# Feed-forward weights in transfers of two units, 128 rows of 16 KB, with the columns and rows that meet them reordered to match

## The diff under test

The stream in HBM stays as it was, and so does the number of bytes. Two neighbouring units of FF1 or FF2 (from FF1's third unit on, all but the last four units of the plan) are now read by one DMA of 2 MB: the two blocks are seen as 256 rows of 8 KB, and each partition takes two neighbouring rows, 16 KB that lie side by side. Such a pair goes to two neighbouring slots, (0,1), (2,3) or (4,5), and is issued when both are free; slot 6 takes none. So the partitions of a unit hold another order of the inner index, and all that meets it has to have the same one: `gate1`, `shift2`, `scale2`, `gate2` come as single transfers of 8 KB rows out of such pairs (source step 16 KB), their units are reordered in the plan, the small vectors are permuted by two new matmuls with 0/1 matrices and four VectorE copies, and `x1` and `relu` are written through strided views so that TensorE's transposes yield the wanted order. `turn_ff` and what follows it now go by pairs of relu blocks, since each transpose reads columns of both; they are placed later in the programs.

```diff
-    late = [("ada", m, t) for m in ("gate1", "shift2", "scale2") for t in range(KC)]
+    late = [("ada", m, 8 * g + KU * r + c) for m in ("gate1", "shift2", "scale2") for g in range(2) for c in range(KU)
+            for r in range(2)]
     plan.extend(ada_pair(0))
     for g in range(KC // 2):
         following = ada_pair(g + 1) if g + 1 < KC // 2 else late[0:4]
-        plan.append(following[0])
-        plan.append(("w", "KV", g))
-        plan.extend(following[1:])
+        if g + 1 < KC // 2:
+            plan.append(following[0])
+            plan.append(("w", "KV", g))
+            plan.extend(following[1:])
+        else:
+            plan.extend(following[0:2])
+            plan.append(("w", "KV", g))
+            plan.extend(following[2:])
     at = 4
-    for name, each in (("Q0", (0, 3, 0, 1)), ("Q1", (0, 1, 1, 1)), ("K1", (4, 4, 4, 4)), ("V1", (4, 4, 4, 4)),
-                       ("VG0", (0, 1, 0, 1)), ("VG1", (0, 0, 1, 0)), ("U0", (0, 1, 0, 0)), ("U1", (1, 0, 0, 0)),
+    for name, each in (("Q0", (0, 2, 0, 2)), ("Q1", (0, 2, 0, 2)), ("K1", (4, 4, 4, 4)), ("V1", (4, 4, 4, 4)),
+                       ("VG0", (0, 2, 0, 0)), ("VG1", (0, 0, 0, 0)), ("U0", (0, 2, 0, 0)), ("U1", (0, 0, 0, 0)),
                        ("OUT", (0,) + (0,) * 15)):
...
+def turned(unit):
+    return unit[1] in ("gate1", "shift2", "scale2", "gate2", "FF1", "FF2")
+def second(unit):
+    return unit[2] // KU % 2 if unit[0] == "ada" else unit[2] % 2
 def place(plan):
     free, slots = [0] * RING, []
     landed = used = 0
-    for unit in plan:
-        slot = free.index(min(free))
-        landed = max(landed, free[slot] + 1) + 1
+    for p, unit in enumerate(plan):
+        if p in JOINED:
+            slot = min((0, 2, 4), key=lambda n: max(free[n], free[n + 1]))
+            landed = max(landed, max(free[slot], free[slot + 1]) + 1) + 2
+        elif p - 1 in JOINED:
+            slot = slots[-1] + 1
+        else:
+            slot = free.index(min(free))
+            landed = max(landed, free[slot] + 1) + 1
         if unit[0] == "ada":
...
 STORED = {unit: n for n, unit in enumerate(UNITS)}
+JOINED = {p for p, unit in enumerate(PLAN) if turned(unit) and second(unit) == 0 and p < len(PLAN) - 4 and (unit[1] == "FF2" or unit[1] == "FF1" and unit[2] >= 2)}
 SLOT = place(PLAN)
-LOADS = [sum(2 if PLAN[n][1] == "KV" else 1 for n in range(p + 1) if SLOT[n] == SLOT[p]) for p in range(len(PLAN))]
+SIGNAL = [SLOT[p] - 1 if p - 1 in JOINED else SLOT[p] for p in range(len(PLAN))]
+LOADS = [sum(2 if PLAN[n][1] == "KV" else 1 for n in range(p + 1) if SIGNAL[n] == SIGNAL[p] and n - 1 not in JOINED)
+         for p in range(len(PLAN))]
...
             return made
+        def turned_cols(t, n):
+            return t[:, HALF * (n // 2):HALF * (n // 2 + 1)].rearrange("p (r c h i) -> p h r c i", r=2, c=KU, h=2)[:, n % 2]
+        def plain_cols(t, n):
+            return t[:, N * n:N * (n + 1)].rearrange("p (c i r) -> p r c i", c=KU, r=2)
...
                         sp.wait_ge(ada_summed, ada_done(*old[1:]))
+            for p, unit in enumerate(PLAN):
+                if p - 1 in JOINED:
+                    continue
+                wait_free(p)
+                if p in JOINED:
+                    wait_free(p + 1)
+                at = SLOT[p]
                 if unit[1] == "KV":
                     part = slice(HALF * (unit[2] % 2), HALF * (unit[2] % 2 + 1))
                     for hf, name in enumerate(("K0", "V0")):
-                        sp.dma_start(raw[:, SLOT[p], 2 * hf:2 * hf + 2, :],
-                                     stream[STORED["w", name, unit[2] // 2]][:, part]).then_inc(raw_in[SLOT[p]], 16)
+                        sp.dma_start(raw[:, at, 2 * hf:2 * hf + 2, :],
+                                     stream[STORED["w", name, unit[2] // 2]][:, part]).then_inc(raw_in[at], 16)
+                elif turned(unit):
+                    first = STORED[unit] - second(unit)
+                    rows = stream[first:first + 2].rearrange("u (i r) d -> (u i) r d", r=2)
+                    if p in JOINED:
+                        sp.dma_start(raw[:, at:at + 2, :, :].rearrange("p s k n -> p (s k n)"),
+                                     rows.rearrange("q r d -> q (r d)")).then_inc(raw_in[at], 16)
+                    else:
+                        sp.dma_start(raw[:, at, :, :], rows[:, second(unit), :]).then_inc(raw_in[at], 16)
                 else:
-                    sp.dma_start(raw[:, SLOT[p], :, :], stream[STORED[unit]]).then_inc(raw_in[SLOT[p]], 16)
+                    sp.dma_start(raw[:, at, :, :], stream[STORED[unit]]).then_inc(raw_in[at], 16)
                 if p == 1:
...
                 pool.wait_ge(relu_ready, n + 1)
-                pool.tensor_tensor(relu[:, n % 2, :], relu[:, n % 2, :], relu[:, n % 2, :], ALU.mult).then_inc(relu_squared, 1)
+                at = turned_cols(relu, n % 2)
+                pool.tensor_tensor(at, at, at, ALU.mult).then_inc(relu_squared, 1)
         @block.scalar
         def _(act):
             def round_unit(s, name, u):
                 w = W_OF[name, u]
-                act.wait_ge(raw_in[SLOT[s]], 16 * LOADS[s])
+                act.wait_ge(raw_in[SIGNAL[s]], 16 * LOADS[s])
                 for hf in range(2):
...
                 act.wait_ge(x1_ready, n + 1)
-                act.activation(x1_hat[:, N * n:N * (n + 1)], x1[:, N * n:N * (n + 1)], ACT.Square,
+                act.activation(plain_cols(x1_own, n), turned_cols(x1, n), ACT.Square,
                                accum_out=x1_sums[:, n:n + 1]).then_inc(x1_squared, 1)
...
                 if n >= 2:
-                    act.wait_ge(ff_turned, n - 1)
+                    act.wait_ge(ff_turned, 2 * (n // 2))
                 else:
                     act.wait_ge(h2_ready, 4)
-                act.activation(relu[:, n % 2, :], bank[4 + n % 2][:, :], ACT.Relu).then_inc(relu_ready, 1)
+                act.activation(turned_cols(relu, n % 2), plain_cols(bank[4 + n % 2], 0), ACT.Relu).then_inc(relu_ready, 1)
...
                     relu_of(u // KQ - 1)
-                if name == "FF1" and u >= 9 and u % KQ == 1:
-                    ff_highs(u // KQ - 2)
-                if (name, u) == ("FF2", 1):
-                    ff_highs(DFF // N - 2)
+                if name == "FF1" and u >= 13 and u % 8 in (5, 6):
+                    ff_highs(2 * ((u - 13) // 8) + (u - 13) % 8)
                 if (name, u) == ("FF2", 2):
                     relu_of(DFF // N - 1)
                 if (name, u) == ("FF2", 5):
+                    ff_highs(DFF // N - 2)
+                if (name, u) == ("FF2", 6):
                     ff_highs(DFF // N - 1)
...
+            def vecs_out():
+                dve.wait_ge(vecs_picked, 1)
+                for r in range(2):
+                    for h in range(2):
+                        rows = slice(P // 2 * h, P // 2 * (h + 1))
+                        dst = vecs_t[rows, :].rearrange("p (m r c) -> p m r c", r=2, c=KU)
+                        src = bank[7][rows, P * r:P * r + V_GSGU - SHIFT2].rearrange("p (m h c) -> p m h c", h=2, c=KU)
+                        dve.tensor_copy(dst[:, :, r, :], src[:, :, h, :]).then_inc(vecs_ready, 1)
             def mod2_add():
                 dve.wait_ge(ada_summed, ada_done("scale2", KC - 1))
+                dve.wait_ge(vecs_ready, 4)
                 both = slice(SHIFT2, SCALE2 + KC)
-                dve.tensor_tensor(mod[:, both], ada_sum[:, both], vecs[:, V_B + SHIFT2:V_B + SCALE2 + KC], ALU.add).then_inc(mod2_added, 1)
+                dve.tensor_tensor(mod[:, both], ada_sum[:, both], vecs_t[:, 0:2 * KC], ALU.add).then_inc(mod2_added, 1)
                 dve.wait_ge(mod2_added, 1)
                 dve.scalar_tensor_tensor(out=a2[:, :], in0=mod[:, SCALE2:SCALE2 + KC], scalar=1.0,
-                                         in1=vecs[:, V_GFFN:V_GFFN + KC], op0=ALU.add, op1=ALU.mult).then_inc(a2_ready, 1)
+                                         in1=vecs_t[:, V_GFFN - SHIFT2:V_GFFN - SHIFT2 + KC], op0=ALU.add, op1=ALU.mult).then_inc(a2_ready, 1)
             def gate_diag(i):
                 m, at, n = (("gate1", GATE1, KC), ("gate2", GATE2, KC // 2))[i]
                 dve.wait_ge(ada_summed, ada_done(m, n - 1))
-                dve.tensor_tensor(mod[:, at:at + n], ada_sum[:, at:at + n], vecs[:, V_B + at:V_B + at + n], ALU.add).then_inc(gate_added, 1)
+                dve.wait_ge(vecs_ready, 4)
+                dve.tensor_tensor(mod[:, at:at + n], ada_sum[:, at:at + n], vecs_t[:, at - SHIFT2:at - SHIFT2 + n], ALU.add).then_inc(gate_added, 1)
                 dve.wait_ge(gate_added, i + 1)
...
-                at = slice(N * n, N * (n + 1))
                 dve.wait_ge(half_used, halves_done("OUT", 2 * KQ + 2 * n + 1))
-                dve.wait_ge(gate_ready, n + 1)
+                dve.wait_ge(gate_ready, 2 * (n // 2) + 2)
                 dve.wait_ge(x_own_loaded, 16)
```

(66 more changed lines are left out.)

## What the kernel has to compute

```python
mod = c_act @ w_ada[l] + b_ada[l]
shift1, scale1, gate1, shift2, scale2, gate2 = jnp.split(mod, N_MOD, axis=-1)

h = modulate(rms_norm(x, g_mix[l]), shift1, scale1)
proj = h @ w_in[l]            # q, k, v, f_logit, u_g, v_g
...
mix = jnp.concatenate([attn, sgu], axis=-1) @ w_out[l]
x = x + gate1[:, None, :] * mix

h2 = modulate(rms_norm(x, g_ffn[l]), shift2, scale2)
ff = jnp.square(jax.nn.relu(h2 @ w_ff1[l])) @ w_ff2[l]
x = x + gate2[:, None, :] * ff
```

## Where the time went without the edit

| | |
|---|---|
| time, median of 3 runs | 797.05 us (795.33 to 797.32) |
| the profiled execution's own time | 795.12 us |
| its span, slowest core | 793.4 us |
| spans of the 8 cores | 787.7 to 793.4 us |
| PE, DVE, ACT, POOL busy | 84%, 80%, 55%, 6% of the span |
| DMA moved | 259.12 MB, mean 327 GB/s |
| chain that ended last | PE 36%, DMA 33%, DVE 20%, ACT 7% |

### Its profile

The page is one execution under the profiler, slowest core; times in us unless marked ns, Lnnn a source line. Parts: engine busy times, 40 slices in busy tenths (PEclk is TensorE's granted clock), DMA queues, the critical chain, the costliest instruction groups (busy, mean ns, idle before and its releaser), DMA issues.

```text
span 793.4 us, 7572 instructions; the slowest of 8 cores (787.7 to 793.4 us)
## 1 busy us (share of the span) xinstructions
PE 667.2 (84%) x2820; PEld 515.7 (65%) x2820; DVE 632.7 (80%) x646; ACT 434.6 (55%) x599; POOL 47.1 (6%) x38
## 2 busy tenths in 40 slices
PE   5348886879689999878789972999999999999997
PEld 2236765655466777655667762888776777767765
DVE  2769877877868988866899799887778878887876
ACT  5433223245543263254775756777677767766654
POOL 1000000000000000010000006010101111000000
PEclk9769899889789999988999985999999999999999
DMA  8999999998989999999999999999999999999992
GB/s 256 333 323 319 323 338 333 332 331 284 337 314 308 340 344 349 323 350 348 337 338 342 340 337 340 332 344 344 336 334 343 342 342 328 339 342 340 340 332 104
DMA packets 37367, 259.12 MB, mean 327 GB/s; under 512 B 4170, under 2 KB 4426, under 8 KB 6995
## 3 DMA queue, kind: packets, MB, share of 16 engines
q1 hardware_dynamic: 36900, 256.55, 96.1%
q10 hardware_dynamic: 432, 2.10, 0.7%
HBM read 258.11 MB, written 0.52 MB: 326 GB/s over the span
## 4 chain that ended last, share of the span: by engine, by line
PE 36%; DMA 33%; DVE 20%; ACT 7%; issue 2%; SPq 0%; POOL 0%; ACTq 0%; POOLq 0%
DMA raw<-in_stream 31%; PE bank L1075 11%; PE bank L1077 10%; PE bank L1076 10%; DVE w_lo L768 9%; DVE raw L776 8%; ACT w_hi L444 4%; DMA span<-in_span 2%; ACT sq L623 1%; PE bank L1285 1%; PE bank L1219 1%; PE bank L1157 1%; PE bank L1250 1%; PE bank L1269 0%; ACT xhat L452 0%
## 5 line engine op out<-in xcount | busy, mean ns | idle before, releaser
L768 DVE TENSOR_TENSOR w_lo<-raw,w_hi 128x1024 fp32r<-128x1024 f32 x304 | 360.1, 1228 | 100.5 <-ACT w_hi L444 99.0
L444 ACT ACTIVATE w_hi<-raw 128x1024 fp32r<-128x1024 f32 x304 | 304.8, 1051 | 156.1 <-DMA raw<-in_stream 151.2
L1075 PE MATMUL bank<-w_hi,h_hi 128*128 128x512 f32 x608 | 256.6, 422 | 98.4 <-DVE w_lo L768 90.9
L1076 PE MATMUL bank<-w_hi,h_lo 128*128 128x512 f32 x608 | 247.1, 406 | 0.0
L1077 PE MATMUL bank<-w_lo,h_hi 128*128 128x512 f32 x608 | 246.5, 405 | 0.0
L776 DVE SCALAR_TENSOR_TENSOR raw<-raw,c_row 128x2048 f32<-128x2048 f32 x88 | 204.2, 2335 | 19.8 <-DMA raw<-in_stream 19.5
L1075 PEld LDWEIGHTS bank<-w_hi,h_hi 128*128 128x128 f32 x608 | 120.4, 198 | 142.5 <-DVE w_lo L768 86.7
L1077 PEld LDWEIGHTS bank<-w_lo,h_hi 128*128 128x128 f32 x608 | 120.0, 197 | 27.4
L1076 PEld LDWEIGHTS bank<-w_hi,h_lo 128*128 128x128 f32 x608 | 120.9, 199 | 23.2
L1075 PE MATMUL bank<-w_hi,ff_hi 128*128 128x512 f32 x128 | 52.4, 409 | 5.3 <-DVE w_lo L768 5.2
L1077 PE MATMUL bank<-w_lo,ff_hi 128*128 128x512 f32 x128 | 50.0, 391 | 0.0
(11 more groups left out here) (147 smaller groups left out, 471.5 us busy)
## 6 DMA issues: line engine op xcount, KB each, us to landing
raw<-in_stream SPq DMA_DIRECT2D x232, 1024.0 KB, 15.8
raw<-in_stream SPq DMA_DIRECT2D x16, 512.0 KB, 15.0
x_tok<-in_x SPq DMA_DIRECT2D x4, 1024.0 KB, 11.6
x<-in_x_own ACTq DMA_DIRECT2D x1, 1024.0 KB, 19.2
ws<-in_w_s_t ACTq DMA_DIRECT2D x1, 512.0 KB, 10.1
bs<-in_b_s ACTq DMA_DIRECT2D x1, 512.0 KB, 14.0
out<-y SPq DMA_DIRECT2D x2, 256.0 KB, 8.8
vecs<-in_vecs SPq DMA_DIRECT2D x1, 65.0 KB, 19.9
```

Source lines behind the costliest of these rows:

```text
L444: act.activation(w_hi[:, half % HALVES, :, :], raw[:, SLOT[s], 2 * hf:2 * hf + 2, :], ACT.Copy).then_inc(w_rounded, 1)
L768: dve.tensor_tensor(w_lo[:, SLOT[s], 2 * hf:2 * hf + 2, :], raw[:, SLOT[s], 2 * hf:2 * hf + 2, :], w_hi[:, half % HALVES, :, :].bitcast(F3 ...
L1075: pe.matmul(dst, lhsT=hi, rhs=wh, start=start, stop=False)
L1076: pe.matmul(dst, lhsT=lo, rhs=wh, start=False, stop=False)
```

## Forecast, written ahead of the run

From 520 us on the weight stream was taken as the limit, with TensorE close behind. A faster stream (-7 us) and a shallower ring (+2 us) summed to -5 us, 792 us, range 779 to 803.

## On the chip

The edit cost 1.3% of the run time.

The changed kernel took 806.92 us (median of 4 runs, 803.88 to 809.18) against 796.19 us (4 runs, 792.28 to 797.32) of the kernel before on the same chip: a ratio of 1.0133, 95% interval 1.0094 to 1.0172. It is slower by 10.7 us; 792 us had been forecast, and the range ended at 803. On the two other chips of the experiments cores 0 to 3 have a lower granted clock and longer spans than cores 4 to 7 in nearly every execution, of the kernel before too, so the time there is that of cores 0 to 3, and the spans of cores 4 to 7 are given beside it where they tell more.

A forecast was written before the change was run, and what follows sets the result against it.

The forecast's parts named there:

- What bounds the part: From 520 us on, the weight stream limits at 332 to 343 GB/s; TensorE could follow one some 10% faster.
- The rate: Paired feed-forward units, 94.4 MB: half as many DMAs and rows twice as long give 2.5%, -7 us.
- The cost of the shallower ring: Feed-forward stream: six slots in pairs instead of seven single ones lose depth, +2 us, all at the pause before FF1.
- the pause before FF1: TensorE waits 14.3 us there and runs behind until about 545 us; full ring, a pair issued late, +2 us.
- The steady part: Steady flow with pairs: 10 us remain in flight, over the 6.2 of one pair, which suffices; no cost put down.
- Strided views, permuted vectors, two matmuls, four copies, later transposes: Work beside the feed-forward stream: strided views, two small matmuls and four copies should cost nothing that shows.
- The strongest way to the other side: Bandwidth limit unmoved by longer rows; DMA engines empty after the pause and at relu transposes: +4 us, 801; slower overall 0.30.

## Review

### Why the prediction was wrong

The forecast was 792 us, 4 to 5 us less than before: the weight stream of the feed-forward part was to move 2.5% faster with rows of 16 KB (-7 us), and the shallower ring, six slots in pairs for seven single ones, was to cost 2 us. Both terms failed: the first measured 0, the second about 11. The kernel took 806.92 us against 796.19, ratio 1.0133 (1.0094 to 1.0172).

**The main cause of the outcome.** A pair of units is issued when two neighbouring slots out of six are free, and used when both units have landed. That leaves too little queued, and the DMA engines run empty. Between 480 and 760 us they were empty for 12.0 us in the mean of eight cores, against 0.2 us before, and the kernel became 10.7 us slower. From the first matmul of FF1 to the end the changed kernel needed 309.0 us against 298.2. On the slowest core 14.6 us were empty and its span grew by 13.7. With the pairing alone undone, and everything else of the change kept, the engines were at work again for 0.98 to 1.00 of the time and the kernel took 0.996 (0.988 to 1.005) and 0.994 (0.991 to 0.998) of the time of the kernel before, on two other chips. With the same pairs moved by DMAs of 8 KB rows the loss stayed: from that matmul to the end cores 4 to 7 needed 311.6 us, against 299.7 with single units on the same chip. So it is the pairing and not the length of the row.

**What bounds the part: right.** The stream set the pace there: the engines were at work for all of the time, ScalarE waited for landings, and time without a transfer came through to the end almost one for one (11.8 us more of it, 10.8 us more time). This holds for a chip that grants TensorE its full clock in that part.

**The rate: the first step that failed.** A gain of 2.5% was put down for longer rows and half as many DMAs, with no row of the trace behind the figure, although the same paragraph said that the rate looked like a share of memory bandwidth. While at work, the engines moved 338.2 GB/s before and 338.4 after. With most of the compute of the feed-forward layer left out, so that slots came free early, rows of 8 and of 16 KB gave 338 and 335 GB/s, and under 0.5% between them per time at work. The -7 us were 0. The Trainium skill, "HBM Reference", section "Specifications (TRN2)", puts a core's share at about 358 GB/s when both cores of a pair stream. If that is the limit it doesn't depend on the row, and 338 is 94% of it; the runs here show that the row makes no difference where the stream is the limit, and not what sets the 338.

**The cost of the shallower ring: right in kind, sized at 2 us and measured at about 11 (12 us of empty engines).** It was put down for the pause before FF1 alone, and the steady flow was said to suffice. Two things were missing.

- Where pairs begin. The forecast looked at the pause before FF1, where TensorE waits for its input, and took one pair as a little late. About 5.6 us of 30 went there (share 0.81). With the beginning of the pairs moved to the 21st unit of FF1, the dip before FF1 was gone and the same loss stood at the new place, 5 us without any transfer (3 GB/s). The ring was full of single units in the order of its seven slots, the pair needed two neighbours, and the later of them came free two units after the earlier. So the change of pattern costs, wherever it is made.
- The steady part. It was forecast to suffice, with 10 us of transfers in flight. The measured 10.9 us from issue to landing bears that figure out, but the conclusion didn't follow. Of these, 6.2 us are the pair's own bytes, so only 4.7 us are queued ahead; and a pair given to empty engines landed after 8.3 us, about 2 us more than its bytes need. What is left is under 3 us. A single unit in seven slots had 13 us queued ahead, which by the same estimate covers delays of TensorE four times as long. With pairs the share was 0.98 to 0.99 from 510 to 680 us and 0.95 from 680 to 740, which adds up to 6.4 us with the last stretch.

**Strided views, permuted vectors, two matmuls, four copies, later transposes: free, as forecast.** The two kernels with the pairing alone undone contain all of them and were not slower than the kernel before (0.996 and 0.994). Up to 480 us the changed kernel's stream ran at least as before, 331 against 329 GB/s, and FF1 began 2.2 us earlier.

**The strongest way to the other side was nearly the right story at too small a price.** It had the unchanged rate and the empty engines after the pause and later, put them at +4 us and gave 801 us. It named the pause as their place; the gap went with the beginning of the pairs. That the later gaps come at each transposing of relu, as it said, no run shows.

**What depends on the chip.** On a chip where the kernel before takes 813.6 us, the changed kernel took 813.65, ratio 1.001 (0.996 to 1.006), though its DMA engines were just as empty (0.816 where pairs begin, 0.96 after). The slowest core hides the loss there. It is one of cores 0 to 3, where TensorE's clock is 0.81 to 0.88 in the stretches from 510 to 740 us: at 0.81 the 12 matmuls of a unit take 3.2 us, more than the 3.1 of its transfer. With single units PE was busy 60.0 of 60 us on core 0 and ScalarE waited for TensorE and not for the stream. When TensorE sets the pace, a gap in the stream costs only what it makes TensorE wait: from the first matmul of FF1 to the end cores 0 to 3 needed 315.7 us with pairs and 313.1 with single units, for 14 us more of empty engines. Those cores took about 321 GB/s from 560 to 740 us with single units, and the stream with its gaps still gave 320. Cores 4 to 7, whose clock was higher, took 336 with single units, close to the 338 of a stream that is the limit itself, and got 330 with pairs; they needed 308.6 us with pairs and 297.1 with single units, and the whole spans were 801.5 us for the changed kernel and 792.6 for the kernel before (ratio 1.011, 1.009 to 1.013). So the pairing costs 10 to 12 us on each of the three chips, on the cores whose TensorE can nearly keep up with the stream. The kernel before was not traced on the two other chips; what limits it there is read from the kernel with the pairing undone.

**Left open.** Why single units in the permuted order came out 0.4 and 0.6% faster than the kernel before, the second time beyond its interval. The earlier start of FF1 in the changed kernel on the first chip, 2.2 us, is of that size and comes before any pair, but the kernel before has no trace on the other chips to show it there. Of the loss on cores 4 to 7 of the third chip, 11.4 us, 4.1 went away when each unit could be used as soon as its own DMA of 8 KB rows had landed, and 7.3 stayed with the wait for two free neighbours; whether the shorter rows have a part in the 4.1 was not run on that chip. And with all the work done, the two slower chips moved 338.6 and 343.0 GB/s per time at work with pairs of 16 KB rows and 331 to 333 with rows of 8 KB, single or paired; no run shows why, and no time came of it.

### What to carry to other kernels

A stream is kept full by what is queued ahead of the newest transfer, not by what is in flight in all. An estimate of the reserve, as the two kernels here suggest it: take the median time from issue to landing, take off the transfer's own bytes and the start of about 2 us that a pair given to empty engines showed, and compare the rest with the longest wait for a slot (11 against 6.4 us before, under 3 against 12.7 after). Doubling the size of a transfer in a ring of fixed memory takes from this twice, once as the unit freed and once as the unit landed, so it has to bring rate; ask the trace whether GB/s per time at work varies with the size of rows before counting on it. And look at the places where the pattern of slots changes, since a full ring in another order is a gap of its own.

### What the runs showed of the hardware that was not expected

- Chips differ by more than the effect studied: the same kernel took 796.2, 808.6 and 813.6 us on three of them. The cost of the change in the time of the slowest core went from 1.3% on the first to nothing that can be measured on the third, while in the spans of cores 4 to 7 it was 1.1% there.
- On the slower ones TensorE was granted a steady 0.81 in stretches where PE was busy without a break (50.00 of 50 us, 196 matmuls, one every 0.263 us), where on the first chip the clock stayed at 1.00 with PE as busy (50.00 of 50 us, 230 matmuls, one every 0.227 us). This is neither the full clock nor half of it, nor a mean of the two, since the matmuls are evenly spaced. Where the stream had gaps the mean was somewhat higher (0.92 to 0.95 for pairs of 8 KB rows, 0.83 to 0.92 for single units on the same chip), which would give back a part of what a gap costs; how much was not measured.
- Twice the length of a row and half the number of DMAs changed the rate of a stream on all eight cores by under 0.1% where the stream was the limit (338.2 and 338.4 GB/s while at work).
